# The order of fp32r and bf16 products in a projection with stationary weights

**Profiler page.** How to read it: one execution, slowest core, us unless ns; L and a number is a source line. 1 busy time by engine, 2 the same in 40 slices (tenths; PEclk the granted TensorE clock), 3 DMA queues, 4 the chain that set the end, 5 groups by cost and what they waited for, 6 DMA issues and landing times.

```text
span 729.1 us, 12664 instructions; the slowest of 8 cores (716.0 to 729.1 us)
## 1 busy us (share of the span) xinstructions
PE 666.3 (91%) x5024; PEld 541.9 (74%) x5024; DVE 541.8 (74%) x773; ACT 463.8 (64%) x584; POOL 13.8 (2%) x19
## 2 busy tenths in 40 slices
PE   3796999899999999979999999999999994988893
PEld 2595998789999999768986689669867972645451
DVE  3686767776688679787784778978887864788888
ACT  5653875478465965486643855886577544876762
POOL 0000012000000000000000000000000000000000
PEclk9987999989999999979998999999999997999997
DMA  8999999999679896999695999998999899999991
GB/s 254 290 244 268 248 302 288 269 297 282 199 230 308 227 307 179 302 261 311 208 336 173 242 323 268 318 292 268 309 294 300 259 253 253 296 296 322 302 341 58
DMA packets 63710, 196.50 MB, mean 270 GB/s; under 512 B 12996, under 2 KB 16452, under 8 KB 63508
## 3 DMA queue, kind: packets, MB, share of 16 engines
q1 hardware_dynamic: 62580, 191.13, 86.6%
q0 software_dynamic: 1072, 4.57, 2.2%
HBM read 193.28 MB, written 2.39 MB: 268 GB/s over the span
## 4 chain that ended last, share of the span: by engine, by line
PE 58%; DMA 17%; DVE 11%; ACT 5%; issue 5%; SPq 3%; DVEq 0%; ACTq 0%
PE acc L491 21%; DMA ring<-in_w_items 17%; PE acc L496 11%; PE acc L493 6%; DVE wl L385 5%; ACT wh L685 4%; PE acc L527 3%; PE acc L528 3%; PE acc L529 3%; PE score L630 3%; PE score L590 1%; SPq L400 1%; DVE rot L884 1%; PE score L618 1%; PE score L613 1%
## 5 line engine op out<-in xcount | busy, mean ns | idle before, releaser
L385 DVE TENSOR_TENSOR wl<-ring,wh 128x1024 bf16<-128x1024 f32 x336 | 404.0, 1222 | 139.0 <-ACT wh L685 136.5
L685 ACT ACTIVATE wh<-ring 128x1024 fp32r<-128x1024 f32 x336 | 346.2, 1053 | 154.6 <-DMA ring<-in_w_items 129.3
L491 PE MATMUL acc<-xhl,wh 128*128 128x144 f32 (+3 forms) x1664 | 319.2, 304 | 22.2 <-DVE wl L385 16.3
L491 PEld LDWEIGHTS acc<-xhl,wh 128*128 128x128 f32 x1664 | 239.3, 193 | 34.5 <-DVE wl L385 14.9
L496 PE MATMUL acc<-xb,wl 128*128 128x72 bf16 (+3 forms) x1664 | 149.2, 234 | 0.0
L493 PE MATMUL acc<-xhl,wh 128*128 128x392 f32 (+1 forms) x384 | 122.2, 330 | 0.0
L496 PEld LDWEIGHTS acc<-xb,wl 128*128 128x128 bf16 x1664 | 94.0, 99 | 24.6 <-issue 5.9
L527 PE MATMUL acc<-wh,xhl 128*72 128x512 f32 x128 | 74.8, 585 | 9.7 <-DVE wl L385 9.7
L493 PEld LDWEIGHTS acc<-xhl,wh 128*128 128x128 f32 x384 | 74.5, 194 | 0.1
L528 PE MATMUL acc<-wh,xhl 128*72 128x512 f32 x128 | 52.1, 407 | 0.0
L529 PE MATMUL acc<-wl,xb 128*72 128x512 bf16 x128 | 50.2, 392 | 0.0
(11 more groups left out here) (132 smaller groups left out, 531.5 us busy)
## 6 DMA issues: line engine op xcount, KB each, us to landing
ring<-in_w_items SPq DMA_DIRECT2D x336, 512.0 KB, 7.1
cK<-in_cache_k SPq DMA_DIRECT2D x8, 448.0 KB, 7.5
cV<-in_cache_v SPq DMA_DIRECT2D x8, 448.0 KB, 8.3
xw<-in_x_t SPq DMA_DIRECT2D x8, 424.0 KB, 10.8
gates<-in_bias_gates POOLq DMA_DIRECT2D x2, 576.0 KB, 8.2
out_k<-kT SPq DMA_DIRECT2D x24, 36.0 KB, 5.6
out_v<-vT SPq DMA_DIRECT2D x24, 36.0 KB, 4.6
wst<-in_w_st POOLq DMA_DIRECT2D x1, 864.0 KB, 11.0
```

The source lines that it names most:

```text
L385: return nc.vector.tensor_tensor(out, src, hi.bitcast(F32), ALU.subtract)
L491: mm(out, wh[:, slot, kk], upper(k), start=k == 0, stop=False)
L685: go(wh[:, s % HALVES], ring[:, n % RING, half], ACT.Copy).then_inc(w_round, 1)
```

**Old kernel.**

| what | us |
|---|---|
| time, median of three runs | 736.04 |
| profiled execution: span of the slowest core | 729.1 |
| spans of the eight cores | 716.0 to 729.1 |
| TensorE matmuls busy | 666.3 (91%) |
| TensorE weight loads busy (beside the matmuls) | 541.9 (74%) |
| VectorE busy | 541.8 (74%) |
| ScalarE busy | 463.8 (64%) |
| matmuls busy from 100 to 200 us, and from 200 to 300 us | 96.78 and 99.12 |

**Computes.**

```python
def project_in(x, w_in, b_in):
    h = x @ w_in + b_in
    q, k, v, z_b, u, v_a, z_a, g_a, g_b = jnp.split(h, SPLIT_POINTS, axis=-1)
```

**Patch.** In each half, the bf16 product of a tile follows that tile's fp32r product (or both of them, in the items with two), where before all fp32r products of the half came first and then its eight bf16 products. The matmuls, their operands and their number are the same.

```diff
                     mm(out, wh[:, slot, kk], upper(k), start=k == 0, stop=False)
                     if low:
                         mm(out, wh[:, slot, kk], low(k), start=False, stop=False)
-                for kk in range(HK):
-                    x1 = short(half * HK + kk)
+                    x1 = short(k)
                     last = mm(out[:, 0:x1.shape[-1]], wl[:, slot, kk], x1, start=False, stop=half == 1 and kk == HK - 1)
                 last.then_inc(acc_done if half else half_used, 1)
```

**Estimate beforehand.** TensorE, busy 97 to 99% through the projections, was taken as the bound: narrow pairs +21 us and 272-column pairs +19 to +30 make +40 to +51 us, about two thirds reaching the end (+32), so 768 us, range 745 to 790.

**After the run.** Slower: a run takes 6.0% more time than it did.

| | before | after |
|---|---|---|
| time, us | 735.9 | 776.3 to 783.3 |
| ratio, 95% interval | | 1.0601 (1.0561 to 1.0642), slower |
| span of core 5, us | 729.1 | 777.0 |
| TensorE matmuls busy on core 5, us | 666.3 | 730.9 |
| TensorE without a matmul on core 5, us | 62.8 | 46.1 |

By the ratio the kernel went from 735.9 to about 780 us.

A forecast was written before the change was run, and what follows sets the result against it.

The forecast's parts named there:

- an fp32r load beside a short bf16 matmul is left uncovered: Alternating pairs: each fp32r load, read as 117 ns, falls behind a bf16 matmul of 30 or 58 ns, too short to cover it.
- The size of the narrow pair: Pair of 144 and 72 columns: from 151 to about 61 + 117 = 178 ns, 768 times, +21 us.
- The 272-column pair: Pair with a 272-column fp32r matmul: from 194 to 232 to 253 ns, 512 times, +19 to +30 us.
- the added work: TensorE work added by the slower narrow and 272-column pairs together: +40 to +51 us.
- the items with two fp32r products would not change: Projections with two fp32r products: matmuls of 264 or 392 columns, bf16 ones too, cover the load, so no change.
- about two thirds of the added work would reach the end: Part is hidden where TensorE waits for weights, before 100 us and after 300 us; about two thirds counts, +32 us.
- The way to the other side: Loads running ahead over several matmuls: 272-column pairs gain some 20 ns each, kernel near 726 us; faster by over 2%: 0.04.

**Why the prediction held in direction, and which term was too small.**

The main cause of the slowdown: TensorE loads the weights of the next matmul while the present one streams, and no further ahead as far as these runs show. The load of an fp32r tile takes about 110 ns. That the two overlap shows in the order of before, where 272-column tiles came every 136 ns, not 115 + 110. In groups of eight the load lay, but for the first of each half, beside an fp32r matmul of 144 or 272 columns (61 or 115 ns by the bf16 matmuls' 0.42 ns a column); alternating, it lies beside a bf16 matmul of 72 or 136 columns (30 or 58 ns) and sticks out. That makes a narrow pair 195 ns instead of 151, 768 times, and a 272-column pair 252 instead of 194, 512 times: 63.5 us of TensorE work. Halving the weight columns of that load (and with them the output partitions of the fp32r product), with every streamed column and every change of type kept, took 55 and 52 ns out of the pairs and brought the kernel to a ratio of 1.011 (0.998 to 1.024) against the kernel before, where the change stood at 1.060.

Point by point:

- That an fp32r load beside a short bf16 matmul is left uncovered: right. Twice the bf16 columns in the changed order added 1 ns to the narrow pair and 4 to the other, and no time to the kernel; in the order of before the same columns cost 23 us.
- The size of the narrow pair, foretold as 61 ns of columns plus a load of 117, 178 ns: too small, and this is the step that missed. It measured 195, so the term was +44 ns and 34 us instead of +27 ns and 21 us. Columns and load alone (61 + 110) leave about 24 ns over, and so they do with the halved load: 140 - 61 - 55 = 24. The 272-column pair has the same remainder (252 - 115 - 110 = 27), but its forecast of 232 to 253 ns had allowed up to 21 ns for slower columns, and 252 lies at its upper end. By pairs and tiles the added work was about 69 us, not the 40 to 51 foretold, and the kernel ended some 44 us later, at about 780 us, not 32 later, at 768.
- That the items with two fp32r products would not change: nearly so. A tile grew by 11 ns (264 columns) and about 15 (392), 5 us of work; with the change in these items alone the kernel took 733.5 us beside 732.7.
- That about two thirds of the added work would reach the end: about right. On core 5 the matmuls' busy time grew by 64.6 us and the span by 47.9, 0.74 of it; the other 16.7 us filled gaps of TensorE, 8.0 of them in the scores' wait for the rotated q and k, 10.9 us before and 2.9 after. The share isn't a constant: with 45 us of columns added to the bf16 matmuls in the order of before, half arrived.
- The way to the other side, that weight loads run ahead over several matmuls: not seen. A narrow pair would then be bound by its loads together, about 110 + 34 ns; it took 195.

The Trainium skill, "TensorE: Matmul & The Clock Gate", section "LDWEIGHTS (loading the stationary operand)", puts a weight load at its columns divided by 1.2 in nanoseconds; worked out from that, an estimate of 107 ns for 128 columns and 53 for 64. These runs agree: 64 columns fewer took 52 to 55 ns out of a pair.

The same page of the Trainium skill, section "Weight-path perf modes — Fast Weight Load (FWL) and DoubleRow", says that the faster load applies to 128 weight columns of a type other than fp32. For the bf16 loads the trace of before agrees: eight bf16 tiles with a load each passed in 0.27 us, 34 ns a tile.

What stays open is the remainder of about 25 ns in each pair, and the 11 to 15 ns of the wide tiles. It is there with the full and the halved load, so it is not the load's length. Nor is all of it a price of alternating: inside a group of the order of before, 272-column fp32r tiles start 126 ns apart (median of the trace's start times, the first tile of each group left out), 11 more than their 115 ns of columns. As an estimate, then, some 11 of the 25 ns go with an fp32r matmul in either order, and some 11 to 15, what the wide tiles gained with their loads covered, with the change between the two types; no run here isolates either.

**What to carry to other kernels.**

With stationary weights, as in this kernel, the order of the matmuls decides which load lies beside which stream: put a slow weight load behind a long matmul, and group the short matmuls whose loads are fast, instead of alternating them. Before reordering, write down for each pair of neighbours the columns of the one and the load of the next; take the larger of the two times for each pair and add them up. That sum is most of the cost; in this kernel's alternating pairs some 25 ns a pair came on top. Where the load is already covered, as in the 264- and 392-column items here, the order hardly matters.

**What was not expected.**

- TensorE has room behind a short bf16 matmul that can be used: in the changed order 72 and 136 more columns per pair cost 1 and 4 ns, where 72 and 136 columns take 30 and 58.
- The remainder of about 25 ns per alternating pair is the same for 144 and 272 columns and for 64 and 128 weight columns.
- In the changed order, an fp32r matmul that follows a bf16 one is recorded as starting 0.04 us after it, whether the bf16 matmul has 72, 136 or 264 columns (226.15 and 226.19, 245.28 and 245.31, 237.33 and 237.37): such a start is not when its columns stream, and costs have to be read over a whole pair.
